# Four order changes in a one-core diffusion block kernel: a copy ahead of a rounding, a row a tile later, an addition ahead of a block of rows, modulations one place ahead

**Profiler page.** One profiled execution on the slowest core, in us unless ns is written; L12 is line 12 of the kernel. 1 busy time (PEld: TensorE's weight loads), 2 busy tenths in 40 slices (PEclk: granted clock), 3 DMA queues, 4 the chain that ended last, 5 costly groups with the idle time before them and its releaser, 6 DMA issues.

```text
span 1310.8 us, 16742 instructions
## 1 busy us (share of the span) xinstructions
PE 1279.7 (98%) x6140; PEld 1043.2 (80%) x6140; DVE 876.5 (67%) x1397; ACT 604.9 (46%) x1039; POOL 147.1 (11%) x87
## 2 busy tenths in 40 slices
PE   4999999999999999999999999999999999999997
PEld 1778788888888878878778888888888888888886
DVE  3563577752556987768579766556646568868966
ACT  6862221242123543352668655545545443554544
POOL 0216330102230000014530000000000000000000
PEclk9999999999999999999999999999999999999999
DMA  9414220202156455567942544444438986568634
GB/s 381 153 33 145 81 97 1 65 13 66 65 193 221 140 193 202 178 243 273 306 178 84 166 171 158 148 145 161 140 125 280 314 278 227 161 212 263 193 102 162
DMA packets 95098, 220.09 MB, mean 168 GB/s; under 512 B 12436, under 2 KB 12692, under 8 KB 93992
## 3 DMA queue, kind: packets, MB, share of 16 engines
q1 hardware_dynamic: 83184, 189.58, 42.8%
q10 hardware_dynamic: 10040, 23.15, 5.0%
q0 software_dynamic: 1792, 6.29, 1.4%
HBM read 167.59 MB, written 51.40 MB: 167 GB/s over the span
## 4 chain that ended last, share of the span: by engine, by line
PE 86%; DMA 6%; DVE 4%; ACT 2%; POOL 1%; issue 1%; SPq 1%; ACTq 0%; DVEq 0%
PE ps L2719 15%; PE ps L2721 14%; PE ps L2720 14%; PE ps L3255 8%; PE ps L3263 8%; PE ps L3258 7%; PE ps L3093 3%; PE ps L3098 3%; PE ps L3095 3%; PE ps L3281 3%; DMA raw<-in_w_stream 2%; DMA ada_in<-in_w_ada 2%; PE ps L2797 1%; POOL ring_lo L1005 1%; PE ps L2919 1%
## 5 line engine op out<-in xcount | busy, mean ns | idle before, releaser
L1005 POOL TENSOR_TENSOR ring_lo<-raw,ring_hi 128x1024 fp32r<-128x1024 f32 x42 | 102.7, 2455 | 505.2 <-ACT ring_hi L1088 505.1
L2719 PE MATMUL ps<-t_hi,s_hi 128*128 128x512 f32 x392 | 153.1, 391 | 0.0
L2721 PE MATMUL ps<-t_hi,s_lo 128*128 128x512 f32 x392 | 153.1, 391 | 0.0
L2720 PE MATMUL ps<-t_lo,s_hi 128*128 128x512 f32 x392 | 153.1, 390 | 0.0
L1641 ACT ACTIVATE s_hi<-s_raw 128x512 fp32r<-128x512 f32 x112 | 70.5, 629 | 114.3 <-DMA b<-in_w_stream 59.8
L2598 DVE TENSOR_TENSOR s_lo<-s_raw,s_hi 128x512 fp32r<-128x512 f32 x112 | 77.3, 690 | 43.5 <-ACT s_hi L1641 42.9
L2719 PE MATMUL ps<-ring_hi,hT_hi 128*128 128x512 f32 x232 | 94.1, 406 | 0.0
L2721 PE MATMUL ps<-ring_hi,hT_lo 128*128 128x512 f32 x232 | 90.6, 391 | 0.0
L2720 PE MATMUL ps<-ring_lo,hT_hi 128*128 128x512 f32 x232 | 90.6, 390 | 0.0
L2719 PEld LDWEIGHTS ps<-t_hi,s_hi 128*128 128x128 f32 x392 | 73.6, 188 | 16.2 <-DVE t_lo L2602 0.4
L2720 PEld LDWEIGHTS ps<-t_lo,s_hi 128*128 128x128 f32 x392 | 73.6, 188 | 15.9
(11 more groups left out here) (474 smaller groups left out, 3153.5 us busy)
## 6 DMA issues: line engine op xcount, KB each, us to landing
s_raw<-ff_scr SPq DMA_DIRECT2D x112, 256.0 KB, 2.8
raw<-in_w_stream SPq DMA_DIRECT2D x34, 512.0 KB, 4.3
ff_scr<-ffs SPq DMA_DIRECT2D x16, 1024.0 KB, 4.8
t_raw<-in_w_stream SPq DMA_DIRECT2D x64, 256.0 KB, 3.3
w_B_raw<-in_w_stream SPq DMA_DIRECT2D x48, 256.0 KB, 2.7
ff_scr<-ffa SPq DMA_DIRECT2D x16, 768.0 KB, 4.5
b<-in_w_stream SPq DMA_DIRECT2D x48, 256.0 KB, 4.2
ada_in<-in_w_ada SPq DMA_DIRECT2D x8, 1024.0 KB, 15.1
```

The costliest lines, as they stand in the source:

```text
L1005: nc.gpsimd.tensor_tensor(lo_ap, raw_of(i), hi_ap.bitcast(F32), ALU.subtract).then_inc(split, 1)
L2719: M(dst, lhsT=l_hi, rhs=r_hi, start=first, stop=False, skip_group_check=goes_on)
L2720: M(dst, lhsT=l_hi, rhs=r_lo, start=False, stop=False, skip_group_check=goes_on)
L2721: return M(dst, lhsT=l_lo, rhs=r_hi, start=False, stop=last, skip_group_check=goes_on)
```

**Starting point.**

| | before |
|---|---|
| time, median of 3 runs | 1314.22 us (1313.39 to 1314.47) |
| the profiled execution's own time | 1312.61 us |
| its span | 1310.8 us |
| TensorE (PE) busy | 1279.7 us, 98% |
| VectorE (DVE) busy | 876.5 us, 67% |
| ScalarE (ACT) busy | 604.9 us, 46% |
| GpSimd (POOL) busy | 147.1 us, 11% |
| granted TensorE clock, mean | 0.999 |
| chain that ended last | PE 86%, DMA 6%, DVE 4%, ACT 2% |

**Task.**

```python
y_four = _fourier_mix(u) @ four_w_out
o_n = of.transpose(0, 2, 1, 3).reshape(b, l, h * dv).astype(u.dtype) * gn_gain
y_ret = (jax.nn.silu(g) * o_n) @ ret_w_out            # the "heads" rows
y = jax.nn.sigmoid(gate_a) * y_four + jax.nn.sigmoid(gate_b) * y_ret
y_x = y @ w_out
...
mod_x = jax.nn.silu(c) @ w_ada[l] + b_ada[l]          # summed row by row: add_row
sh1, sc1, g1, sh2, sc2, g2 = jnp.split(mod_x[:, None, :], N_MOD, axis=-1)
x = x + g1 * y_x                                      # residual
h2 = _modulate(_rms_norm(x, norm2_gain[l]), sh2, sc2) # z_modulate
x = x + g2 * _sq_relu_mlp(h2, w_mlp1[l], w_mlp2[l])
return _rms_norm(x, final_gain)
```

**Patch.** Four reorderings; no instruction is added or removed.

1. On ScalarE, of `copy_heads(5)` the first half runs ahead of the rounding of `g1_raw` (128 x 2048), the second half behind it. Before, the rounding ran ahead of both.
2. On ScalarE, `row_out(0, 2)` (two one-row copies, each with a store) moves from tile j = 1, between a rounding and `g_copy(7, 2)`, to tile j = 2, between `sigmoid("21", 2)` and `g_copy(6, 3)`.
3. On VectorE, `g_add("12", 5)` goes ahead of `add_row(15)`.
4. On VectorE, `z_modulate(t + 1)` goes ahead of `residual(2, 4 + t)`, for t = 0 to 2; before, it came behind it.

```diff
-            def copy_heads(m):
+            def copy_heads(m, between=None):
...
                 for half in range(2):
                     act.wait_ge(merge_done, ret_count(m, half))
                     A(dst[:, half * 512:(half + 1) * 512], ps[:, 6 + half, :], ACT.Copy).then_inc(r_copied, 1)
+                    if half == 0 and between is not None:
+                        between()
...
             for m in range(2, KT):
-                copy_heads(m)
+                if m == 5:
+                    copy_heads(m, lambda: g_s_hi("g1", g1_hi[:], g1_raw[:]))
+                else:
+                    copy_heads(m)
...
                 if m == 4:
                     load_ada(act, 3)
-                    g_s_hi("g1", g1_hi[:], g1_raw[:])
...
                 sigmoid("12", j)
                 sigmoid("21", j)
+                if j == 2:
+                    row_out(0, 2)
                 g_copy(6, j + 1)
                 g_his(j + 2, LATER_UNITS[2:])
-                if j == 1:
-                    row_out(0, 2)
                 store_y(j)
                 g_copy(7, j + 1)
...
             g_los(6, LATER_UNITS[2:])
+            g_add("12", 5)
             add_row(15)
-            g_add("12", 5)
             g_sums(7)
...
+            z_modulate(0)
             for t in range(4):
-                z_modulate(t)
+                if t < 3:
+                    z_modulate(t + 1)
                 residual(2, 4 + t)
```

**Outcome.** Run time stayed within half a per cent, down by 0.3%.

| | before | after |
|---|---|---|
| time, median of 8 runs each, same chips | 1313.49 us (1310.31 to 1314.47) | 1309.62 us (1307.56 to 1310.61) |
| ratio to the kernel before | | 0.997, 95% interval 0.996 to 0.998 |
| the profiled execution's own time | 1312.61 us | 1309.33 us |
| its span | 1310.8 us | 1307.5 us |
| TensorE busy | 1279.7 us | 1279.9 us |

What follows compares the result with a forecast made beforehand. TensorE, busy 98% of the span, was taken as the bound; waits of 0.8, 0.9, 0.4 and 1.5 us sum to 3.6 us, or 2.8 if VectorE paces; 3.2 was taken: 1311.0 us, range 1309.6 to 1313.3.

Steps and rivals of the forecast that it cites:

- The first wait: Retention's product waits for bank 6, its copy behind the rounding of g1; half the copy ahead removes 0.8 us.
- The second wait: A gate product waits for addition "22" of tile 2, via g_copy(7, 2) behind the row's two copies; 0.9 us goes.
- The fear that the row, moved one tile on, would delay a copy of tile 3: Counter-case at the moved row: it delays a copy of tile 3; about 1314.3 us; within 0.2% 0.37, slower 0.03.
- The third wait: Addition "12" of tile 5 stood behind a row whose weights landed only at 554.37 us; 0.4 us goes.
- The fourth wait: A transpose waits for a modulation behind a DMA-delayed residual; 1.5 us goes, or 0.7 if VectorE paces up to 695 us.
- The strongest counter-case: Transfers and the residual pace 590 to 690 us; TensorE's 2 us returns near 694 us; about 1314.3 us; slower 0.03.

**Why the prediction was wrong in two of its steps, and near in its sum.**

**The main cause.** Of the four waits of TensorE that the change removed three were worth their time, and the largest gain, nearly half of the whole, is one of them: the transposes near 661 us no longer wait for a modulation that stood behind a residual. With this edit alone TensorE's lead over the kernel before grew by 1.70 us at that place and stayed (3.11 us behind it, 3.14 us at 1000 us); with all edits but this one it fell by 0.15 us there, and the 1.7 us wait was in the trace. The timed runs agree but are coarser: the ratio to the kernel before was 0.9991 (0.9981 to 1.0) with this edit alone, 0.9991 (0.9978 to 1.0004) with all but this one, and 0.997 (0.996 to 0.998) with all four. In the stage of the moved row the lead grew by 0.7 us in the profile of the full change and by 1.0 to 1.2 us in four others with that edit (0.24 and -0.09 us in two without it); in the stage of the addition ahead of the block of rows it grew by 0.49 us. Together with 1.70 that is 2.9 to 3.4 us, of 3.9 us measured (2.6 to 5.3); both sums lie within that interval, and the 0.5 to 1.0 us left over is not assigned to a stage.

**The steps that failed.** The first term of the prediction's sum, 0.8 us for the wait for the heads' copy, was worth nothing. The last, for the transposes, was put at 1.1 us (3.2 us less 0.8, 0.9 and 0.4) because VectorE was thought to pace TensorE there, and was worth 1.70 us.

**The first wait, 0.8 us for the heads' copy: counted in full, worth nothing.** The edit lets ScalarE make half of the copy that TensorE's product waits for ahead of a long rounding. The prediction said that with half the copy ahead of the rounding the bank is free in time and that VectorE does not mind, and took the wait for a gain. The bank was free in time. But TensorE then ran ahead of VectorE, whose queue has no gap from 415 to 453 us, and met its remainders and additions at 439 and 456 us. The kernel before has no wait near 439 us; this is the one of the kernel after, in TensorE's timeline:

```profile
438.95 1.20 PE L3104 MATMUL ps<-hT_hi,g_B_lo 128*128 128x512 f32 x4 [0.23 <-DVE g_B_lo L2213]
```

At 456 us one matmul of the kernel before is longer than its neighbours' 0.39 us, which is all that the view shows of a wait that ends in the shadow of the matmul ahead; the same one of the kernel after starts 0.18 us earlier, exactly VectorE's lead:

```profile
456.62 0.50 PE L3093 MATMUL ps<-g_hi,g_B_hi 128*128 128x512 f32 x1
```
```profile
456.44 0.50 PE L3099 MATMUL ps<-g_hi,g_B_hi 128*128 128x512 f32 x1
```

What fixed the time at 460 us in six kernels, with the first edit or without, is VectorE's lead at 425 us: 0.18, -0.50, 0.88, 1.14, 0.43 and -1.42 us for VectorE, and 0.19, -0.48, 0.90, 1.12, 0.45 and -1.41 us for TensorE. With VectorE's work ahead of 439 us cut by 1.0 us, and all four edits in, TensorE gave nothing back. The kernel with all edits but this one has the ratio 0.997 (0.9958 to 0.9982) to the kernel before, as all four have, and with this edit alone it is 1.0014 (1.0001 to 1.0028). VectorE's own place is set by a store on which its sums wait. This is its first sum in the kernel before and in the kernel with the fourth edit alone:

```profile
410.51 2.29 DVE L2171 TENSOR_TENSOR g_a<-hT_hi,hT_lo 128x2048 f32<-128x2048 f32 x1 [7.25 <-DMA yr_scr<-yr_out]
```
```profile
409.37 2.29 DVE L2171 TENSOR_TENSOR g_a<-hT_hi,hT_lo 128x2048 f32<-128x2048 f32 x1 [6.31 <-DMA yf_scr<-yf_out]
```

In the second, VectorE started 1.14 us earlier, and the wait for the copy near 423 us did not appear at all though the order was the old one; nor did it with all edits but the first. The timeline of ScalarE says why: the rounding that the copy stood behind starts right behind a sum of VectorE's, which ended at 420.85 us in the kernel before. This is the rounding in that kernel and in the one with the fourth edit alone.

```profile
421.27 1.92 ACT L1323 ACTIVATE g_hi<-g_raw 128x2048 fp32r<-128x2048 f32 x1 [3.09 <-DVE ada_acc L2145]
```
```profile
420.13 1.92 ACT L1323 ACTIVATE g_hi<-g_raw 128x2048 fp32r<-128x2048 f32 x1 [2.15 <-DVE ada_acc L2145]
```

So the 0.8 us was the lead of TensorE over VectorE in that execution, seen by way of ScalarE; with the copy moved it shows at VectorE's next results instead.

**The second wait, 0.9 us behind the row's two copies: right in kind, near in size.** Between the starts the kernel before loses 1.08 us there (1.99 us from one start to the next against 0.91 us in regular running); the profiled execution of the full change won back 0.69 us of it:

```profile
489.69 1.07 PE L3098 MATMUL ps<-hT_hi,g_B_lo 128*128 128x512 f32 x4
491.68 0.50 PE L3093 MATMUL ps<-g_hi,g_B_hi 128*128 128x512 f32 x1 [0.93 <-DVE sig_b L2224]
```

The rest is VectorE: ScalarE's copy now waits for a sum of VectorE's that ended at 488.9 us, 0.15 us later than in the kernel before. With all edits but the first, where VectorE was 1.1 us early, the stage won 1.23 us. The fear that the row, moved one tile on, would delay a copy of tile 3 did not come true: that copy still waited for its product on TensorE (0.74 us idle ahead of it, in which the store was issued too).

**The third wait, 0.4 us for an addition queued behind a row of sums that waits for its weights: right.** In all five kernels with the addition ahead of the row the lead grew by 0.48 or 0.49 us there. Without it one grew by 0.05 us and one, whose weights came at another moment, by 0.37 us.

**The fourth wait, 1.5 us behind a residual: right in mechanism, its size doubted for a wrong reason.** The prediction said that VectorE works without a break from 658.74 us, moves only 0.7 us of work into earlier idle time, and may so hold TensorE to 0.7 us. Two readings failed. First, the queue does have a gap, where it waits for TensorE's next transposes; this row of the kernel before stood 25 us further down in the same timeline:

```profile
684.16 1.00 DVE L2385 TENSOR_SCALAR hq<-ps,a,mod 128x256 f32<-128x256 f32 x2 [1.08 <-PE ps L2797]
```

Over a microsecond of slack means that TensorE and not VectorE sets the pace there. With two remainders of VectorE computed twice, about 1.4 us of added work ahead of that gap, TensorE lost 0.56 us, and not 1.4. Second, what was read as unbroken work held a stall. The remainders `h_lo` by tile, before and after (ns shortest, median, longest; first and last start in us):

```profile
L1046 POOL TENSOR_TENSOR h_lo<-a_raw,h_hi x4: 1288/1294/1297, 661.2 to 666.6; 128x512 fp32r<-128x512 f32 x4
L2376 DVE TENSOR_TENSOR h_lo<-a_raw,h_hi x4: 680/682/1739, 666.7 to 669.6; 128x512 fp32r<-128x512 f32 x4
```
```profile
L1046 POOL TENSOR_TENSOR h_lo<-a_raw,h_hi x4: 1294/1298/1304, 659.9 to 663.7; 128x512 fp32r<-128x512 f32 x4
L2380 DVE TENSOR_TENSOR h_lo<-a_raw,h_hi x4: 681/684/692, 665.0 to 666.8; 128x512 fp32r<-128x512 f32 x4
```

Before, VectorE's first remainder takes 1739 ns instead of 682, since it starts at 666.74 us, when GpSimd's last one runs (666.64 us, 1.29 us long). After, GpSimd is done at 665.0 us, just as VectorE begins. So VectorE came 0.73 us forward by the order and 1.06 us by this. What the end of the stall was worth can only be estimated, as no run kept it with the new order. Ahead of it VectorE's lead was 1.71 us and TensorE's became 3.05 us; the 1.34 us between them is 0.26 us more than the gap of 1.08 us holds. In the kernel with the fourth edit alone it is 3.11 less 2.02 us, about what the gap holds. So by this estimate 0.3 us at most of the 1.70 us came from the stall, and the gap that the prediction overlooked accounts for the rest.

**The sum.** Forecast were 3.2 us and 1311.0 us; measured were 3.9 us and 1309.62 us, at the very edge of the range from 1309.6 us. That the sum was near is luck in part, as its errors cancel: 0.8 us too much for the first wait, and 0.6 us too little for the fourth (1.1 us against 1.70). Beside that, idle times as listed are short of what a wait costs, since a matmul's record (0.39 us) outlasts the step to the next (0.23 us): 1.5 us listed and 1.70 won, 0.4 and 0.49, 0.9 and 1.08 lost. The strongest counter-case, that the stretch from 590 to 690 us is paced by its transfers and gives back what was gained ahead of it, did not hold: in five kernels that led by 1.35 to 2.61 us at 565 us, the lead was unchanged at 659 us.

**What to carry to other kernels.**

A wait of the engine that bounds is worth its time only up to the lead that it has over the other queues. Look for the next place at which it meets each queue. Where that queue has no idle time in between, as VectorE from 415 to 453 us here, the gain can come to nothing; where the queue itself waits for the bounding engine, as VectorE at 684 us, it can stay in full. Read the bounding engine's loss from start to start, not from its listed idle time, and look at longest against median duration before calling a queue unbroken, since a stall can sit inside an instruction.

**What the runs showed of the hardware.**

A remainder on VectorE that reads two SBUF tensors (128x512) took 1732 to 1744 ns instead of 680 in all three kernels with the old order of modulations, where it met GpSimd's remainder of the same shape. In the kernel before GpSimd's ended at 667.93 us and VectorE's at 668.48 us. In the five kernels with the modulations moved, where GpSimd was done or within 0.2 us of it, the longest was 692 to 740 ns. Both orders show the same once more at the next pair of remainders: VectorE's two `w_B_lo` took 695 and 1790 ns in the kernel before and 692 and 1792 ns in the kernel after, the first of each begun ahead of GpSimd's remainder `w_T_lo`, the second while it ran.

```profile
L2451 DVE TENSOR_TENSOR w_B_lo<-w_B_raw,w_B_hi x2: 695/1242/1790, 674.3 to 674.9; 128x512 fp32r<-128x512 f32 x2
674.72 3.13 POOL L1052 TENSOR_TENSOR w_T_lo<-w_T_raw,w_T_hi 128x512 fp32r<-128x512 f32 x2 [6.80 <-ACT w_T_hi L1553]
```

The residuals just ahead of `h_lo`, which have one operand in PSUM, ran beside GpSimd's remainders in 0.69 us. The Trainium skill, page "SBUF — State Buffer", section "SBUF: two separate sides", says that VectorE and GpSimd share one pair of SBUF ports as an exclusive lock, held for the whole instruction, which a VectorE instruction with two SBUF inputs needs against a GpSimd instruction that reads SBUF; the trace agrees, with the 1.06 us that VectorE's first remainder lost and its end 0.55 us behind GpSimd's, near the 0.68 us that it takes alone. No run here took GpSimd's remainder away with the old order kept, so the cause rests on these coincidences in eight traces.
